# Gate and up for 256 tokens: three 256-column products become a 512- and a 256-column one, and the work behind them moves between engines

## The chip, the core and the metric

One core of a Trainium2 chip runs one program. Its engines are TensorE (PE; its weight loads are PEld), VectorE (DVE), ScalarE (ACT), GpSimd (POOL) and SyncE (SP, which issues the loads). Each works through its own queue of instructions in the order in which they are written, and waits on semaphores that other engines raise. The metric is device time in microseconds (us), the median of some executions; less is better.

## The reference

Two blocks over 256 tokens of 1024 features, each with two layers. The second block works on the 256 tokens and on 256 context tokens beside them, and scales, shifts and gates its rows by a modulation that a matrix makes from one condition vector for the tokens and one for the context (`c`, `c_ctx`). Cut to what the change touches:

```
def swiglu_ffn(h, w_in, w_out):                       # 1024 -> 2 x 2816 -> 1024
    gate, up = jnp.split(h @ w_in, 2, axis=-1)
    return (jax.nn.silu(gate) * up) @ w_out

def first_block(x, ...):
    for l in range(DEPTH):
        x = x + FFN_RESID * swiglu_ffn(rms_norm(x, ffn1_norm[l]), ffn1_w_in[l], ffn1_w_out[l])
        ...                                           # mixers: attention, scan, gmlp
        x = x + FFN_RESID * swiglu_ffn(rms_norm(x, ffn2_norm[l]), ffn2_w_in[l], ffn2_w_out[l])

def second_block(x, c, ctx, c_ctx, w_mod, b_mod, ...):
    for i in range(DEPTH):
        ml = (s_c @ w_mod[i] + b_mod[i]).reshape(-1, 3, 3, D)
        mc = (s_cc @ w_mod[i] + b_mod[i]).reshape(-1, 3, 3, D)
        ...                                           # ffn, mixer, ffn, modulated by ml and mc
```

Everything is float32.

## The kernel before

**Precision.** A product of two float32 matrices is made from three products of a shorter format: each operand x is split into a high part xh and a low part xl = x - xh, and `mm3` (lines 549 to 551) sums high x high, low x high and high x low in one bank of PSUM, the memory into which TensorE writes. The weights are split while they stream in. A *slab* of 1 MB (`raw`, three buffers) is loaded by SyncE; it falls into two *parts* of 128x1024. For each part ScalarE makes the high part `whi` (line 1139) and VectorE the low part `wlo` (line 1625). Four buffers hold `whi` and `wlo`, so the split of part i waits until TensorE has used part i - 4. `until` and `ahead` put these splits into the queues of ScalarE and VectorE in a fixed place: ahead of the work on slab s stand the splits up to three parts past it.

**An ffn.** There are eight: f1 and f2 of each layer of the first block and g2 of the last layer take 256 tokens, three others (g1 of both layers, g2 of the first) 512. In time: f1 0, mixers, f2 0, f1 1, mixers, f2 1, then the 512-token ones, and g2 1 last. Gate and up run in 11 *groups*; group g is a gate slab and an up slab of 256 features each. For 256 tokens a slab is 2 parts x 8 chunks of 128 inputs, with `mm3` on 256 columns (the tokens) for each: 48 products, 96 in a group, 1056 in an ffn. Then a group's rest:

- ScalarE: silu of the gate bank into `sg` (line 1238), two `whi`, later `hh`, the high part of the hidden rows (line 1249), two `whi`;
- VectorE: `sg` times the up bank (line 1799), then `hl`, the low part (line 1807).

`down` multiplies `hh` and `hl` with the second matrix in parts of 12 products of 512 columns.

**Modulation.** The two vectors x matrix products of the second block are spread over the ffn before they are needed. A *step* multiplies 128 rows of the matrix with a condition's 128 numbers and adds them up in `macc` (line 1754), once for each of the two conditions (`who`): two VectorE instructions of 128x1024. Eight steps make one of 18 parts, which TensorE then sums (line 562), ScalarE copies (line 1227) and TensorE turns (line 570). `MOD_PARTS` says which ffn makes which parts, and `mod_point` at which *place* a step stands: place 2g is behind the splits ahead of gate slab g, place 2g + 1 is behind `hl` of group g, places from 22 on lie in `down`.

A `Ledger` numbers every event, so that a wait for an event (`e.at`) names the semaphore and the value; `new` hands out the eight banks of PSUM in rings and waits for the last reader of a bank.

Of the kernel before, what the change touches and what calls it, by code (L numbers as in the profile page):

```python
# [12 lines left out]
P = 128  # L13
# [15 lines left out]
SHORT, LONG = (0, 1, 2, 3), (4, 5, 6, 7)  # L29
ALL, TURNED, VALUES = tuple(range(8)), (4, 5), (6, 7)  # L30
NRAW = 3
# [7 lines left out]
def tile_order(name, T):  # L39
# [4 lines left out]
MOD_PARTS = {("f1", 0): (0, 1), ("f2", 0): (2, 3, 4), ("f1", 1): (5, 6), ("f2", 1): (7, 8),  # L44
             ("g1", 0): (9, 10, 11), ("g2", 0): (12, 13, 14), ("g1", 1): (15, 16, 17)}


def mod_point(name, n, i):

    if name[0][0] == "g":  # L50
        return 1 + i // 2
    if name == ("f1", 0):
        return 6 + 5 * i // 4
    return 4 + 11 * i // 8 if n == 2 else 2 + i
# [17 lines left out]
            "probs": "pr npr", "probs_kept": "npT", "attended_hi": "yna", "scan": "cv dte expE expc st wexp", "squares": "ssa xn qkq"},  # L72
# [4 lines left out]
            "residual": "X X3 sgg nt Y Yg", "mean_square": "ms", "gate_cols": "gcol", "norm_cols": "aff wT"},  # L77
# [6 lines left out]
class Ledger:  # L84
# [187 lines left out]
def build(nc, w, consts, out, known):  # L272
# [3 lines left out]
    with ExitStack() as ctx:  # L276
# [3 lines left out]
        def place(name, shape, dt=F32, off=None):  # L280
# [4 lines left out]
            if off is None:  # L285
# [24 lines left out]
        xT = {512: (place("xTh", [P, KD, 512], F32R), place("xTl", [P, KD, 512], F32R)),  # L310
              256: (place("xTh256", [P, KD, 256], F32R, off=R0), place("xTl256", [P, KD, 256], F32R, off=R0 + 8 * KB))}
# [16 lines left out]
        sg = arena("sg", [P, 2, 512], 88 * KB)  # L328
        mraw = [arena(f"mraw{i}", [P, 2, D], (28 + 8 * i) * KB) for i in range(2)]
# [77 lines left out]
        bank = [ctx.enter_context(nc.psum_tensor(f"bank{i}", [P, 512], F32)) for i in range(BANKS)]  # L407
# [126 lines left out]
        def _(pe):  # L534
            e = Signals(L, "pe")

            def new(*key, ring=ALL):

                u = ring[L.units[ring] % len(ring)]
# [13 lines left out]
            def mod_sums(name, at):  # L553

                if (name, at) in mods.sums:
                    c = mods.sums[name, at]
                    pe.wait_ge(*e.at("mod_step", c, KD - 1))
                    ps = new("modp", c)
                    for half in range(2):
                        for who in range(2):  # L560
                            o = 64 * half + 32 * who
                            m = pe.matmul(ps[o:o + 32, :], ones[:, 0:32], macc[c % 2][:, who, 512 * half:512 * half + 512],  # L562
                                          start=True, stop=True, skip_group_check=True)
                    m.then_inc(*e.inc("modp", c))
# [35 lines left out]
            def feature_major(key, T, units, xh, xl, norm=None, ring=ALL):  # L600
# [19 lines left out]
            def rows_by(key, name, ps, xh, xl, k0, total, parts=None, hidden=None, norm=None, ring=ALL):  # L620
# [23 lines left out]
            def rows_by_tile(keys, name, ps, xh, xl, k0, total, ring=ALL, ahead_of_tile=lambda t: None):  # L644
# [23 lines left out]
            def token_major(keys, name, tiles, xh, xl, by_tile=0, ring=ALL, norm=None, ahead_of_tile=lambda t: None):  # L668
# [9 lines left out]
            def turn_in(name, T, ready):  # L678
# [6 lines left out]
                for tiles in groups:  # L685
                    for half in range(2):
                        ks = range(4 * half, 4 * half + 4)
                        if len(ps) < KD:
                            ps += [new("turn", name, k) for k in ks]
# [7 lines left out]
            def turn_y(name, src, chunks, T, ready, ring=ALL):  # L697
# [21 lines left out]
            def ffn(name, T):  # L719
                turn_in(name, T, ("xn", name))  # L720
                for g in range(GROUPS):
                    for half, part in enumerate(("gate", "up")):
                        if g == 9 and half == 1 and name in GATES_OF:
                            gate_row(GATES_OF[name])
                        feature_major((name, part, g), T, [(part, name, g, i) for i in range(T // 256)], *xT[T],
                                      norm=name if g + half == 0 else None)
                        if name == ("f1", 0) and g + half == 0:
                            turn_parameters()
                        mod_sums(name, 2 * g + half)
# [1923 lines left out]
```

## Time and profile before

| | |
|---|---|
| time, median of 3 runs (lowest to highest) | 3223.52 us (3222.69 to 3224.70) |
| span of the profiled execution | 3219.9 us |
| TensorE busy / its weight loads | 3158.0 us (98%) / 2716.0 us (84%) |
| VectorE, ScalarE, GpSimd busy | 1957.7 us (61%), 1304.9 us (41%), 129.7 us (4%) |
| loaded from memory | 493.09 MB, 153 GB/s over the span |

The span is the time from the first to the last instruction of one profiled execution; what lies around it, 3.6 us to the median of the runs, is start and end. Busy time counts only the instructions that compute. Matmuls are pipelined, and the profile's duration of one reaches past the start of the next, so the time of one product in a stream is read from start to start.

### The profile page before, as it was taken

What the parts mean: (1) busy time and instruction counts of PE and PEld (TensorE: products, weight loads), DVE (VectorE), ACT (ScalarE), POOL (GpSimd) and SP (SyncE); (2) the same over time, 40 slices, a digit from 0 to 9 for tenths busy, and PEclk for the clock granted to TensorE, in tenths of its full rate; (3) what the DMA queues carried; (4) which work ended last, traced back from release to release, by engine and by line L of the source; (5) the groups of instructions that cost most, each with busy time, mean ns of one, the idle gap of its engine ahead of it and who ended that gap; (6) DMA issues with size and microseconds to landing.
All of it is one profiled execution on the core that took longest, in us unless ns stands there. A gap on an engine that the chain in (4) does not pass through costs nothing.

```text
span 3219.9 us, 43005 instructions
## 1 busy us (share of the span) xinstructions
PE 3158.0 (98%) x17310; PEld 2716.0 (84%) x17310; DVE 1957.7 (61%) x2697; ACT 1304.9 (41%) x1797; POOL 129.7 (4%) x160
## 2 busy tenths in 40 slices
PE   8999999999999999999999999999999999999998
PEld 8988889899888898888888888788887888887797
DVE  6868778777687686773344444766335743345655
ACT  5446644444466444322233332332223222245543
POOL 1000000000000000000000000300000000021000
PEclk9999999999999999999999999999999999999999
DMA  7765358666554675543322222254324533253354
GB/s 250 239 202 174 129 196 268 228 226 227 172 177 134 196 242 187 196 157 101 108 92 74 86 90 85 96 179 144 111 93 144 179 115 104 93 139 91 112 182 152
DMA packets 334911, 496.96 MB, mean 154 GB/s; under 512 B 11042, under 2 KB 221884, under 8 KB 334716
## 3 DMA queue, kind: packets, MB, share of 16 engines
q1 hardware_dynamic: 330652, 483.46, 45.6%
q0 software_dynamic: 4064, 10.77, 1.6%
q8 instruction: 139, 2.28, 0.3%
q14 instruction: 56, 0.46, 0.0%
HBM read 493.09 MB, written 1.10 MB: 153 GB/s over the span
## 4 chain that ended last, share of the span: by engine, by line
PE 94%; DVE 3%; issue 1%; ACT 1%; DMA 0%; POOL 0%; SPq 0%; DVEq 0%; POOLq 0%; ACTq 0%
PE bank L549 30%; PE bank L551 30%; PE bank L550 30%; PE bank L562 1%; PE bank L693 1%; DVE wlo L1625 1%; PE bank L708 0%; PE bank L978 0%; DMA raw<-in_w_in_dram 0%; DVE bank L2401 0%; DVE small L2397 0%; ACT npr L1573 0%; PE bank L570 0%; POOL small L2469 0%; PE bank L809 0%
## 5 line engine op out<-in xcount | busy, mean ns | idle before, releaser
L1625 DVE TENSOR_TENSOR wlo<-raw,whi 128x1024 fp32r<-128x1024 f32 (+1 forms) x780 | 936.0, 1213 | 908.8 <-ACT whi L1139 906.9
L1139 ACT ACTIVATE whi<-raw 128x1024 fp32r<-128x1024 f32 (+1 forms) x780 | 814.4, 1049 | 1115.7 <-PE bank L551 1105.1
L549 PE MATMUL bank<-xTh,whi 128*128 128x256 f32 (+1 forms) x3200 | 1045.6, 327 | 9.9 <-DVE xTl L1706 8.2
L550 PE MATMUL bank<-xTl,whi 128*128 128x256 f32 (+1 forms) x3200 | 1040.1, 325 | 0.0
L551 PE MATMUL bank<-xTh,wlo 128*128 128x256 f32 (+1 forms) x3200 | 1039.9, 325 | 0.0
L549 PEld LDWEIGHTS bank<-xTh,whi 128*128 128x128 f32 x3200 | 610.8, 191 | 72.9 <-issue 22.6
L551 PEld LDWEIGHTS bank<-xTh,wlo 128*128 128x128 f32 x3200 | 610.7, 191 | 49.6
L550 PEld LDWEIGHTS bank<-xTl,whi 128*128 128x128 f32 x3200 | 611.0, 191 | 47.9 <-issue 0.2
L549 PE MATMUL bank<-whi,hh 128*128 128x512 f32 x968 | 377.6, 390 | 0.0
L551 PE MATMUL bank<-whi,hl 128*128 128x512 f32 x968 | 376.7, 389 | 0.0
L550 PE MATMUL bank<-wlo,hh 128*128 128x512 f32 x968 | 376.6, 389 | 0.0
L1754 DVE SCALAR_TENSOR_TENSOR macc<-mraw,scc,macc 128x1024 f32<-128x1024 f32 x252 | 311.9, 1279 | 3.8
L549 PE MATMUL bank<-whi,xTh 128*128 128x512 f32 (+2 forms) x768 | 298.3, 388 | 2.3 <-DVE xTl L1719 1.3
L551 PE MATMUL bank<-whi,xTl 128*128 128x512 f32 (+2 forms) x768 | 294.7, 384 | 0.0
L550 PE MATMUL bank<-wlo,xTh 128*128 128x512 f32 (+2 forms) x768 | 294.5, 383 | 0.0
L549 PEld LDWEIGHTS bank<-whi,hh 128*128 128x128 f32 x968 | 181.7, 188 | 40.7 <-issue 3.4
L551 PEld LDWEIGHTS bank<-whi,hl 128*128 128x128 f32 x968 | 181.7, 188 | 38.2
L550 PEld LDWEIGHTS bank<-wlo,hh 128*128 128x128 f32 x968 | 181.7, 188 | 37.0
L1249 ACT ACTIVATE hh<-sg 128x512 fp32r<-128x512 f32 x121 | 76.5, 632 | 290.5 <-DVE sg L1799 290.5
L549 PEld LDWEIGHTS bank<-whi,xTh 128*128 128x128 f32 x768 | 144.3, 188 | 30.8 <-issue 4.2
L551 PEld LDWEIGHTS bank<-whi,xTl 128*128 128x128 f32 x768 | 144.1, 188 | 27.9
L550 PEld LDWEIGHTS bank<-wlo,xTh 128*128 128x128 f32 x768 | 144.3, 188 | 26.5
(353 smaller groups left out, 2350.7 us busy)
## 6 DMA issues: line engine op xcount, KB each, us to landing
raw<-in_ffn_w_in_dram SPq DMA_DIRECT2D x176, 1024.0 KB, 5.2
raw<-in_ffn_w_out_dram SPq DMA_DIRECT2D x80, 1024.0 KB, 5.1
mraw<-in_w_mod_dram SPq DMA_DIRECT2D x72, 1024.0 KB, 5.1
raw<-in_w_in_dram SPq DMA_DIRECT2D x44, 1024.0 KB, 5.1
raw<-in_ret_w_in_dram SPq DMA_DIRECT2D x24, 1024.0 KB, 5.1
raw<-in_w_branch_dram SPq DMA_DIRECT2D x12, 1024.0 KB, 5.0
raw<-in_nat_w_qkv_dram SPq DMA_DIRECT2D x12, 1024.0 KB, 5.1
raw<-in_ffn_w_out_dram SPq DMA_DIRECT2D x16, 512.0 KB, 3.6
```

What stands on the lines that cost most here:

```text
L549: pe.matmul(ps, lh, rh, start=start, stop=False, skip_group_check=True)
L550: pe.matmul(ps, lh, rl, start=False, stop=False, skip_group_check=True)
L551: return pe.matmul(ps, ll, rh, start=False, stop=stop, skip_group_check=True)
L562: m = pe.matmul(ps[o:o + 32, :], ones[:, 0:32], macc[c % 2][:, who, 512 * half:512 * half + 512], start=True, stop=True, skip_group_check= ...
L693: m = pe.transpose(ps[k][:, t * P:(t + 1) * P], xn[:, t, k * P:(k + 1) * P], ident)
L1139: nc.scalar.activation(hi, src, ACT.Copy).then_inc(*e.inc("hi", key, part))
L1249: A(hh[:, o:o + 512], sg[:, b, :], ACT.Copy).then_inc(*e.inc("hhi", name, g, i))
L1625: nc.vector.tensor_tensor(lo, src, hi.bitcast(F32), ALU.subtract).then_inc(*e.inc("lo", key, part))
L1754: m = STT(a, wk, s, a, ALU.mult, ALU.add) if k else TS(a, wk, s, None, ALU.mult)
```

## The change

For 256 tokens the high and the low part of the input stand side by side in one tile, `xT256` (128 x 8 x 2 x 256). One product of 512 columns takes `whi` against both, a second one of 256 columns takes `wlo` against the high part and is added to the second half of the same bank: two instructions instead of three, and each of the two parts of a slab now has a bank of its own (a pair of neighbouring banks). The two halves of a bank must then be added, since the result is their sum. ScalarE copies the low halves out of PSUM (`glow`, `ulow`), VectorE adds them to the high halves (into `sg` for gate, `us` for up), ScalarE takes silu of `sg` in place, GpSimd multiplies `us` by `sg` in place, and ScalarE and VectorE make `hh` and `hl` from `us`. The banks are handed out in new rings (pairs 0 to 5, `down` 2 to 5, modulation 6 and 7).

The modulation's parts are spread anew: f2 0 makes two instead of three, g1 1 four instead of three, and the steps stand at other places. The last four parts (from 14 on), which the context does not need, take one condition only.

```
-MOD_PARTS = {("f1", 0): (0, 1), ("f2", 0): (2, 3, 4), ("f1", 1): (5, 6), ("f2", 1): (7, 8),
-             ("g1", 0): (9, 10, 11), ("g2", 0): (12, 13, 14), ("g1", 1): (15, 16, 17)}
+MOD_PARTS = {("f1", 0): (0, 1), ("f2", 0): (2, 3), ("f1", 1): (4, 5), ("f2", 1): (6, 7),
+             ("g1", 0): (8, 9, 10), ("g2", 0): (11, 12, 13), ("g1", 1): (14, 15, 16, 17)}
+ROWS_ONLY = 14
...
     if name[0][0] == "g":
-        return 1 + i // 2
-    if name == ("f1", 0):
-        return 6 + 5 * i // 4
-    return 4 + 11 * i // 8 if n == 2 else 2 + i
+        return 1 + i // 2 if n == 3 else 1 + 3 * i // 8
+    return 6 + 4 * i // 3 if name == ("f1", 0) else 1 + 5 * i // 3
...
+            def mm2(ps, k, wh, wl):
+
+                x = xT256[:, k, :, :].rearrange("p a t -> p (a t)")
+                pe.matmul(ps[:, :], wh[:, k, :], x, start=k == 0, stop=False, skip_group_check=True)
+                return pe.matmul(ps[:, 256:512], wl[:, k, :], xT256[:, k, 0, :], start=False, stop=k == KD - 1,
+                                 skip_group_check=True)
...
+            def feature_pairs(key, u, norm=None):
...
+                for mc, k in order:
+                    if norm and mc == 0:
+                        pe.wait_ge(*e.at("xT", norm, k))
+                    if mc not in w:
+                        w[mc] = split_ready(key, mc)
+                        ps[mc] = new(*u, mc, ring="pairs")
+                    m = mm2(ps[mc], k, *w[mc])
...
+            def low_half(dst, part, name, g, stage, summed):
+
+                act.wait_ge(*e.at(part, name, g))
+                if g:
+                    act.wait_ge(*e.at(summed, name, g - 1))
+                A(dst.rearrange("p (m t) -> p m t", m=2), halves_of(part, name, g)[1], ACT.Copy).then_inc(*e.inc(stage, name, g))
...
+                    if T == 256:
+                        ahead(until, (name, "gate", g))
+                        low_half(glow, "gate", name, g, "glow", "gsum")
+                        act.wait_ge(*e.at("gsum", name, g))
+                        A(sg[:, g % 2, :], sg[:, g % 2, :], ACT.Silu).then_inc(*e.inc("sg", name, g, 0))
...
                     ahead(until, (name, "up", g))
+                    if T == 256:
+                        low_half(ulow, "up", name, g, "ulow", "usum")
...
+            def summed(dst, low, part, name, g, kept, stage):
+
+                dve.wait_ge(*e.at(kept, name, g))
...
+                TT(dst.rearrange("p (m t) -> p m t", m=2), halves_of(part, name, g)[0],
+                   low.rearrange("p (m t) -> p m t", m=2), ALU.add).then_inc(*e.inc(stage, name, g))
...
                     mod_steps(name, 2 * g)
+                    if T == 256:
+                        summed(sg[:, g % 2, :], glow, "gate", name, g, "glow", "gsum")
                     ahead(until, (name, "up", g))
-                    for i in range(per):
+                    if T == 256:
+                        summed(us[:, g % 2, :], ulow, "up", name, g, "ulow", "usum")
+                    for i in range(per if T == 512 else 0):
...
+            def products(name):
+
+                for g in range(GROUPS):
...
+                    pool.wait_ge(*e.at("sg", name, g, 0))
+                    pool.wait_ge(*e.at("usum", name, g))
+                    nc.gpsimd.tensor_tensor(us[:, g % 2, :], us[:, g % 2, :], sg[:, g % 2, :], ALU.mult)\
+                        .then_inc(*e.inc("ht", name, g, 0))
```

How the order of instructions moves is seen in one group of f2 0. ScalarE's queue before, one group from the splits behind `hh` to the next `hh` (the wait of each instruction stands in brackets: `pe_gate` is a finished gate slab, `dve_ht` the product):

```order
L1139 ACTIVATE whi_55<-raw_49 128x1024 [waits pe_up,raw0_landed]
L1139 ACTIVATE whi_52<-raw_50 128x1024 [waits pe_used,raw1_landed]
L1238 ACTIVATE sg<-bank 128x512 [waits dve_hidden,pe_gate]
L1139 ACTIVATE whi_53<-raw_50 128x1024 [waits pe_gate,raw1_landed]
L1139 ACTIVATE whi_54<-raw_51 128x1024 [waits pe_used,raw2_landed]
L1249 ACTIVATE hh<-sg 128x512 [waits dve_ht]
```

and now:

```order
L1193 ACTIVATE whi_55<-raw_49 128x1024 [waits pe_up,raw0_landed]
L1193 ACTIVATE whi_52<-raw_50 128x1024 [waits pe_used,raw1_landed]
L1288 ACTIVATE glow<-bank 128x512 [waits dve_sums_kept,pe_gate]
L1297 ACTIVATE sg<-sg 128x512 [waits dve_sums_kept]
L1193 ACTIVATE whi_53<-raw_50 128x1024 [waits pe_gate,raw1_landed]
L1193 ACTIVATE whi_54<-raw_51 128x1024 [waits pe_used,raw2_landed]
L1288 ACTIVATE ulow<-bank 128x512 [waits dve_sums_kept,pe_up]
L1318 ACTIVATE hh<-us 128x512 [waits pool_ht]
```

Before, silu read the bank as soon as TensorE was through; now the copy `glow` does, silu waits for VectorE's sum (`dve_sums_kept`), `ulow` comes in ahead of `hh`, and `hh` waits for GpSimd's product (`pool_ht`). The two `whi` behind silu and the two behind `hh` stand where they stood.

VectorE's queue before, over one group of f2 0 with two steps (an `L1754` pair is a modulation step):

```order
L1625 TENSOR_TENSOR wlo_59<-raw_49,whi_55 128x1024 [waits act_hi]
L1625 TENSOR_TENSOR wlo_56<-raw_50,whi_52 128x1024 [waits act_hi]
L1754 SCALAR_TENSOR_TENSOR macc_85<-mraw_84,scc,macc_85 128x1024 [waits dve_mod_step,mod1_landed]
L1754 SCALAR_TENSOR_TENSOR macc_85<-mraw_84,scc,macc_85 128x1024
L1625 TENSOR_TENSOR wlo_57<-raw_50,whi_53 128x1024 [waits act_hi]
L1625 TENSOR_TENSOR wlo_58<-raw_51,whi_54 128x1024 [waits act_hi]
L1799 TENSOR_TENSOR sg<-sg,bank 128x512 [waits pe_up,act_sg]
L1807 TENSOR_TENSOR hl<-sg,hh 128x512 [waits act_hhi,dve_ht]
L1754 SCALAR_TENSOR_TENSOR macc_85<-mraw_84,scc,macc_85 128x1024 [waits dve_mod_step,mod1_landed]
L1754 SCALAR_TENSOR_TENSOR macc_85<-mraw_84,scc,macc_85 128x1024
```

and now, over one group with one step and the start of the next:

```order
L1694 TENSOR_TENSOR wlo_59<-raw_49,whi_55 128x1024 [waits act_hi]
L1694 TENSOR_TENSOR wlo_56<-raw_50,whi_52 128x1024 [waits act_hi]
L1823 SCALAR_TENSOR_TENSOR macc_87<-mraw_86,scc,macc_87 128x1024 [waits dve_mod_step,mod1_landed]
L1823 SCALAR_TENSOR_TENSOR macc_87<-mraw_86,scc,macc_87 128x1024
L1859 TENSOR_TENSOR sg<-bank,glow 128x512 [waits act_lows_kept]
L1694 TENSOR_TENSOR wlo_57<-raw_50,whi_53 128x1024 [waits act_hi]
L1694 TENSOR_TENSOR wlo_58<-raw_51,whi_54 128x1024 [waits act_hi]
L1859 TENSOR_TENSOR us<-bank,ulow 128x512 [waits dve_hidden,act_lows_kept]
L1889 TENSOR_TENSOR hl<-us,hh 128x512 [waits act_hhi,pool_ht]
L1694 TENSOR_TENSOR wlo_59<-raw_51,whi_55 128x1024 [waits act_hi]
L1694 TENSOR_TENSOR wlo_56<-raw_49,whi_52 128x1024 [waits act_hi]
L1823 SCALAR_TENSOR_TENSOR macc_87<-mraw_86,scc,macc_87 128x1024 [waits dve_mod_step,mod1_landed]
```

The sum of gate stands between the step of the even place and the two `wlo` of the group's middle; the sum of up stands where the product stood, and `hl` waits for GpSimd and ScalarE instead of for VectorE's own product and ScalarE.

## Rows read from the trace of the kernel before

**Rows 1.** The profile's busy time by engine, and the chain that ended last.
```profile
PE 3158.0 (98%) x17310; PEld 2716.0 (84%) x17310; DVE 1957.7 (61%) x2697; ACT 1304.9 (41%) x1797; POOL 129.7 (4%) x160
...
PE 94%; DVE 3%; issue 1%; ACT 1%; DMA 0%; POOL 0%; SPq 0%; DVEq 0%; POOLq 0%; ACTq 0%
```

**Rows 2.** Windows: us, length, busy time by engine, granted clock, DMA share, GB/s.
```profile
500.00:520.00 20.00, 20.00 (x169) 20.00 (x169) 18.37 (x18) 8.86 (x12) 0.00 (x0) 1.00 0.81 262
2940.00:2960.00 20.00, 17.52 (x138) 12.29 (x136) 17.74 (x62) 14.39 (x34) 0.00 (x0) 1.00 0.08 24
```

**Rows 3.** TensorE's timeline: start, duration; f2 0, the last three rows from two `down`.
```profile
455.72 0.36 PE L549 MATMUL bank<-xTh,whi 128*128 128x256 f32 x1
...
577.02 0.28 PE L549 MATMUL bank<-xTh,whi 128*128 128x256 f32 x1
577.14 0.28 PE L550 MATMUL bank<-xTl,whi 128*128 128x256 f32 x1
...
585.30 0.40 PE L549 MATMUL bank<-whi,hh 128*128 128x512 f32 x1
...
2400.25 0.39 PE L549 MATMUL bank<-whi,hh 128*128 128x512 f32 x1
...
2400.93 0.39 PE L549 MATMUL bank<-whi,hh 128*128 128x512 f32 x1
```

**Rows 4.** ScalarE's timeline in f2 0; in brackets idle time and who ended it.
```profile
502.86 0.63 ACT L1249 ACTIVATE hh<-sg 128x512 fp32r<-128x512 f32 x1 [2.55 <-DVE sg L1799]
503.39 1.04 ACT L1139 ACTIVATE whi<-raw 128x1024 fp32r<-128x1024 f32 x1
...
507.82 0.60 ACT L1238 ACTIVATE sg<-bank 128x512 f32<-128x512 f32 x1 [1.76 <-PE bank L551]
508.32 1.06 ACT L1139 ACTIVATE whi<-raw 128x1024 fp32r<-128x1024 f32 x1
...
522.28 1.06 ACT L1139 ACTIVATE whi<-raw 128x1024 fp32r<-128x1024 f32 x1 [1.39 <-PE bank L551]
```

**Rows 5.** VectorE's timeline in f2 0; x2 is two instructions.
```profile
502.13 0.69 DVE L1799 TENSOR_TENSOR sg<-sg,bank 128x512 f32<-128x512 f32 x1
503.59 0.69 DVE L1807 TENSOR_TENSOR hl<-sg,hh 128x512 fp32r<-128x512 f32 x1 [0.77 <-ACT hh L1249]
504.20 2.47 DVE L1754 SCALAR_TENSOR_TENSOR macc<-mraw,scc,macc 128x1024 f32<-128x1024 f32 x2
506.59 2.35 DVE L1625 TENSOR_TENSOR wlo<-raw,whi 128x1024 fp32r<-128x1024 f32 x2
508.86 2.47 DVE L1754 SCALAR_TENSOR_TENSOR macc<-mraw,scc,macc 128x1024 f32<-128x1024 f32 x2
...
520.38 1.41 DVE L1754 TENSOR_SCALAR macc<-mraw,scc 128x1024 f32<-128x1024 f32 x2
...
523.38 1.23 DVE L1625 TENSOR_TENSOR wlo<-raw,whi 128x1024 fp32r<-128x1024 f32 x1 [0.45 <-ACT whi L1139]
```

**Rows 6.** The timeline around a GpSimd instruction: VectorE, GpSimd, then GpSimd, ScalarE.
```profile
451.02 0.16 DVE L1655 SCALAR_TENSOR_TENSOR small<-small 128x1 f32<-128x1 f32 x1
...
451.26 0.56 POOL L2469 TENSOR_TENSOR small<-small,cols 128x1 f32<-128x1 f32 x1 [80.09 <-DVE small L1655]
...
452.92 0.56 POOL L2469 TENSOR_TENSOR small<-small,cols 128x1 f32<-128x1 f32 x1 [1.10 <-DVE small L1655]
453.50 0.72 ACT L1164 ACTIVATE xn<-X,small 128x512 f32<-128x512 f32 x1 [0.25 <-POOL small L2469]
```

**Rows 7.** GpSimd's and VectorE's timeline where both work on 512-token rows.
```profile
2051.21 1.29 POOL L2552 TENSOR_TENSOR Y<-Y,gbm 128x512 f32<-128x512 f32 x1
...
2054.69 2.27 POOL L2552 TENSOR_TENSOR Y<-Y,gbm 128x512 f32<-128x512 f32 x1
...
2051.32 4.50 DVE L1625 TENSOR_TENSOR wlo<-raw,whi 128x1024 fp32r<-128x1024 f32 x2
```

More of the change, by code:

```diff
@@ L561, in mod_sums @@
                             o = 64 * half + 32 * who
-                            m = pe.matmul(ps[o:o + 32, :], ones[:, 0:32], macc[c % 2][:, who, 512 * half:512 * half + 512],
+                            m = pe.matmul(ps[o:o + 32, :], ones[:, 0:32], macc[c % 2][:, who if who in whos_of(c) else 0, 512 * half:512 * half + 512],
                                           start=True, stop=True, skip_group_check=True)
@@ L688, in turn_in @@
                         if len(ps) < KD:
-                            ps += [new("turn", name, k) for k in ks]
+                            ps += [new("turn", name, k, ring="turns" if T == 256 or name == ("g1", 0) else "all") for k in ks]
                         for t in tiles:
@@ L720, in ffn @@
                 turn_in(name, T, ("xn", name))
+                L.units["pairs"] = 0
+                if name == ("g1", 0):
+                    L.units["all"] = 0
                 for g in range(GROUPS):
@@ L756, in mixers, with project @@
                 nm = ("mx", l)
[L758 to L759 removed]
+                def project(name, units, norm=None, ring="all"):
+                    token_major([((name, l), 0), ((name, l), 1)], units, range(2), *xT[256], norm=norm, ring=ring)
                 def gate_banks(br, n):
[L762 removed]
+                    return {t: new("gp", l, br, n, t, ring="long" if br else "all") for t in range(2)}
                 def gate_part(br, n, ps, part):
@@ L786, in scan_sums @@
                     m.then_inc(*e.inc("csp", l, c))
-                    ps = new("cbp", l, c, ring=TURNED if c else ALL)
+                    ps = new("cbp", l, c, ring="turned" if c else "all")
                     for g in range(2):
@@ L795, in scan_inside @@
                     pe.wait_ge(*e.at("MT", l, c))
-                    ps = new("yd", l, c, ring=SHORT if c else ALL)
+                    ps = new("yd", l, c, ring="short" if c else "all")
                     for h in range(8):
@@ L945, in mixers @@
                 for n in range(2):
-                    wo[n] = {t: new("wop", l, n, t, ring=SHORT) for t in range(2)}
+                    wo[n] = {t: new("wop", l, n, t, ring="short") for t in range(2)}
                     rows_by((("wo", l, n), 0), ("wop", l, n), wo[n], *xT[256], 0, 8)
@@ L1041, in pair_scores @@
                 p, t = divmod(i, 2)
-                ps = [new("nsp", i, s, ring=SHORT) for s in range(2)]
+                ps = [new("nsp", i, s, ring="short") for s in range(2)]
                 for half in range(2):
@@ L2530, in _, with steps @@
                 norm(("f2", l), 256)
+                products(("f2", l))
+            def steps(name):
+                for at in range(34):
+                    mod_steps(name, at)
             def gate_rows_out(l):
@@ L2537, in _ @@
             norm(("g1", 0), 512)
+            steps(("g1", 0))
             gate_rows_out(0)
```

140 lines of the change are left out of this document (90 added, 50 removed).

## The prediction

> **What bounds the kernel now.** I read the engines' shares and the chain first: TensorE is busy for 98% of the span and the chain lies on it for 94% [rows 1]. So time can be won only by giving TensorE less to do, and is lost as soon as anything keeps it waiting. In the stretch of f2 0 from 500 to 520 us it has no gap (20.00 of 20.00), while VectorE is busy for 18.37 of 20.00: a second engine stands close behind [rows 2]. Then the timeline of TensorE gives two prices. A 256-column product starts every 0.120 us and a 512-column one every 0.2267 us (0.68 for three) [rows 3]. The columns alone would take 106.7 and 213.3 ns at the 2.4 GHz that the granted clock of 1.00 means, so each instruction carries about 13.3 ns that does not grow with its columns. Gate and up of f2 0 last from 455.72 to 585.30 us, 129.6 us [rows 3]: 1056 products make 126.7, and the modulation sums of TensorE the other 2.9.
>
> Last the timelines of ScalarE and VectorE in one group of f2 0, from which I take start-to-start times, since neighbouring rows of an engine overlap a little [rows 4, 5]:
> - `whi` to the `wlo` made from it 1.10 us (522.28 to 523.38); two `wlo` in a row 2.27 (506.59 to 508.86);
> - a 512-wide sum or product on VectorE to the ScalarE instruction behind it 0.73 (502.13 to 502.86); `hh` to `hl` 0.73 (502.86 to 503.59);
> - `hh` to the next `whi` 0.53, silu to the next `whi` 0.50;
> - `hl` to what follows it 0.61; one modulation step (two `macc`) 2.39 (504.20 to 506.59), the first step of a part 1.41.
>
> **The change on TensorE.** A pair (512 and 256 columns) costs 0.2267 + 0.120 = 0.3467 where three products cost 0.360: 13.3 ns less. An ffn of 256 tokens has 22 × 16 = 352 pairs: 122.0 us for 126.7, a gain of 4.7; in the five ffn 23.5. No row shows the two widths in alternation. If the smaller one loaded its weights unseen and took its 106.7 of columns alone, an ffn would gain another 4.7; if every pair cost as three do, nothing. I take the middle, which is the rows' own price.
>
> The Trainium skill (TensorE: Matmul & The Clock Gate, "Wait — 56ns, not 53.3ns?") gives a warm stream about 2.5 ns over the columns for each matmul, where the rows here show 13.3. By that rule an estimate for a pair is 2.5 ns less than three products, 0.9 us for an ffn, and speaks against the change; the row decides.
>
> **The change on the other engines.** The order of instructions says what a group of the new kernel does, and the rows of before give the durations. ScalarE copies the low half and must then wait for VectorE's sum before silu; the next two `whi` stand behind silu. VectorE's two `wlo` stand behind those. The product goes to GpSimd, and ScalarE's `hh`, with the next two `whi` behind it, waits for that. So the conversions of one group form one closed chain:
> - sum of up to GpSimd: 0.69 [rows 5], and 0.08 for the hand-over (451.02 + 0.16 to 451.26) [rows 6]; the product 1.29, the price of a 128x512 product that has the memory to itself [rows 7]; 0.02 to ScalarE (452.92 + 0.56 to 453.50) [rows 6]. To the start of `hh`: 2.08;
> - `hh` to `whi` 0.53, `whi` to `wlo` 1.10, two `wlo` 2.27, sum of gate to silu 0.73, silu to `whi` 0.50, to `wlo` 1.10, two `wlo` 2.27, and the next sum of up.
>
> That is 10.58 us for a group, whatever TensorE does. TensorE needs 32 × 0.3467 = 11.09. Without modulation the chain just keeps up, with 0.51 to spare, and g2 1, which has no modulation, gains its 4.7.
>
> The four other ffn (f1 0, f2 0, f1 1, f2 1) have modulation steps, and these stand where the chain passes: at place 2g between the `wlo` and the sum of gate, at 2g + 1 between `hl` and the `wlo`. At an even place a step adds its full 2.39 (a first one 1.41). At an odd place `wlo` starts 0.73 + 0.61 + 2.39 = 3.73 after `hh` instead of 0.53 + 1.10 = 1.63, so it adds 2.10 (a first one 1.12). Neither place lies in the chain's gaps, in which VectorE waits for GpSimd and ScalarE. For f2 0, f1 1 and f2 1 the formula 1 + 5i // 3 puts twelve steps ahead of the last up slab: at 2, 4, 6, 12, 16 (5 × 2.39), 14 (1.41), 7, 9, 11, 17, 19 (5 × 2.10) and 1 (1.12), together 25.0. A copy of a modulation row behind silu adds 0.5.
>
> So, counted from the end of the first gate slab: the first sum of up comes at 5.55 (its slab) + 0.73 and a hand-over of 0.1 = 6.4; ten groups later, at 6.4 + 105.8 + 25.0 + 0.5 = 137.7, the last. The `wlo` of the last part of up starts 2.27 + 0.73 + 0.50 + 1.10 + 2.27 = 6.87 ahead of that, at 130.8. Another 1.2 for it and 2.77 for eight pairs: TensorE is through at 134.8. With the first slab's 5.55 that is 140.4 against 129.6, 10.8 more. Then `down`: the step at place 21 lets the fourth `wlo` there start at 137.7 + 2.08 + 3.73 = 143.5 and end at 144.7, wanted at 134.8 + 3 × 2.72 = 143.0 (a part is twelve 512-column products): 1.7 more. Together 12.5 for each of the three. f1 0 starts its steps at place 6: eleven ahead of the end, 23.0 and the copy's 0.5, less a lead of 2.7 that the conversions have until then and 7 × 0.51 that TensorE's slower pace gives back, 17.2 over TensorE's 122.0 and 1 us of its sums. I set that against the 129.6 of f2 0, whose products are as many: 10.6, and with 2.1 in `down` much the same 12.7.
>
> Sum: 3 × 12.5 + 12.7 - 4.7 = 45.5. The profiled execution's span is 3219.9, so 3265.4; the median shown lies 3.6 above it: **3269 us, 1.4% slower**.
>
> Nothing else is priced. ScalarE's own work in a group (four `whi`, two copies, silu, `hh`) is about 6.7 of 11 us. Loads were at 0.81 of the queues' time in the busiest stretch [rows 2] and now have more time for each slab. The modulation that moves to g1 1 falls on stages of 512 tokens, where VectorE works half as much for each step as before.
>
> **The bounds.** GpSimd's product took 1.29 undisturbed and 2.27 when VectorE ran beside it; there two `wlo` took 4.50 instead of 2.35 [rows 5, 7]. I take 1.29: between the sum of up and `hl` VectorE has nothing to run. At 2.27 the chain would be 11.56: ten groups × 0.98 × 4 ffn = 39 more, and g2 1 loses 5 instead of winning 4.7. On the other side, hand-overs that are 0.5 shorter in a group give back 4 × 10 × 0.5 = 20.
>
> The Trainium skill (SBUF — State Buffer, "SBUF: two separate sides") says that VectorE instructions with two SBUF inputs and GpSimd lock each other out for whole instructions. The trace agrees (2.27 for 1.29); here it would cost only if the two met.
>
> **The rivals.**
> - *The conversions stay ahead* (faster). VectorE's work in a group is 4 × 1.135 + 3 × 0.61 + some 2.8 of modulation = 9.2 us, under TensorE's 11.09, and before it carried 18.37 of 20.00 without one gap. If lead and gaps took the steps in, TensorE would remain the bound: 3223.5 - 23.5 = 3200. It would need a chain of 11.09 where I get 10.58 + 2.5 = 13.1; a price 2.0 us too high in every group decides. Against it: the order leaves no choice to an engine. 9 in 100; a case between, about as fast as before, 6 in 100.
> - *GpSimd's product is disturbed* (slower than forecast): 3269 + 39 + 10 = 3318. For it speak only rows with another neighbour [rows 7]. 8 in 100.
> - *TensorE's clock falls in the gaps.* From 2940 to 2960 it was idle for 12% and the clock stayed at 1.00 [rows 2]; the gaps here are of that share. 2 in 100, beyond the range.
> - *My forecast*: 75 in 100, with a range of its own of 3245 to 3295.
>
> **Range.** 3230 to 3305 leaves out the faster case and most of the disturbed one. A measurement of this kernel can tell about 0.2% (6 us) from no change. Faster 0.10, same 0.06, slower 0.84.
>
> **What would show it.** Right: `sg` of silu waits for the sum, and `whi` comes behind it; TensorE's idle time in the four ffn with modulation is some 15 us each, released by `wlo`, and none in g2 1, which is 4 to 5 us shorter; a stretch from `usum` to `usum` is near 10.6 without a step and 2.1 to 2.4 longer with one. Wrong: 128 pairs in less than 44 us all through f2 0 (the conversions kept up), a `us` product of over 1.5 us (disturbed), a pair far from 0.347, or VectorE waiting for modulation loads.

## The result, and the profile after

| | before | changed |
|---|---|---|
| time, median of 4 runs each (lowest to highest) | 3223.64 us (3222.69 to 3224.70) | 3295.47 us (3292.79 to 3297.75) |
| ratio, 95% interval | | 1.0226 (1.0211 to 1.0240) |
| span of the profiled execution | 3219.9 us | 3295.2 us |

2.3% slower, where 3269 (1.4%) was forecast and 3230 to 3305 given as the range (3245 to 3295 for the forecast's own case, which the measurement just passes). First the page of the changed kernel: busy time by engine, and the chain that ended last, by engine and by line.

```profile
PE 3172.7 (96%) x15550; PEld 2631.5 (80%) x15550; DVE 1948.5 (59%) x2720; ACT 1351.0 (41%) x1907; POOL 200.2 (6%) x215
...
PE 77%; DVE 14%; ACT 3%; issue 3%; POOL 2%; DMA 0%; SPq 0%; DVEq 0%; ACTq 0%; POOLq 0%
PE bank L567 23%; PE bank L569 22%; PE bank L568 22%; DVE wlo L1694 6%; DVE macc L1823 4%; PE bank L623 3%; ACT whi L1193 2%; POOL us L2558 2%; PE bank L624 2%; DVE us L1859 1%; DVE sg L1859 1%; ACT hh L1318 1%; PE bank L738 1%; PE bank L753 0%; PE bank L582 0%
```

Beside [rows 1]: the chain that set the end lies on TensorE for 77% of the span instead of 94%, and the lines that it runs over beside it are the conversions, the modulation steps, the two sums, `hh` and GpSimd's product. The three lines of TensorE that lead (L567 to L569) are the stages that still use three products. No engine is overloaded: VectorE is busy for less of the span than before.

The windows of the changed kernel (length, busy time of TensorE, its weight loads, VectorE, ScalarE, GpSimd, granted clock, DMA share, GB/s): two from f2 0, one from g2 1.

```profile
500.00:520.00 20.00, 19.50 (x110) 16.55 (x109) 15.62 (x17) 8.00 (x11) 1.29 (x1) 1.00 0.62 203
540.00:560.00 20.00, 16.42 (x93) 13.81 (x92) 14.87 (x15) 9.56 (x14) 1.28 (x1) 1.00 0.49 162
3130.00:3150.00 20.00, 20.00 (x115) 17.38 (x114) 11.70 (x13) 10.02 (x14) 2.57 (x2) 1.00 0.63 202
```

Where [rows 2] has no gap on TensorE in f2 0, it is now idle for 3.58 us of 20 (540 to 560), and VectorE, ScalarE and the loads have room too: nobody is full, each waits for the next. g2 1, without modulation, has no gap.

One group of f1 1, from VectorE's, ScalarE's and GpSimd's timelines (start, duration; in brackets the idle time before and who ended it).

```profile
735.25 0.68 DVE L1859 TENSOR_TENSOR us<-bank,ulow 128x512 f32<-128x512 f32 x1
738.14 0.69 DVE L1889 TENSOR_TENSOR hl<-us,hh 128x512 fp32r<-128x512 f32 x1 [2.20 <-ACT hh L1318]
739.02 2.36 DVE L1694 TENSOR_TENSOR wlo<-raw,whi 128x1024 fp32r<-128x1024 f32 x2 [0.19 <-ACT whi L1193]
741.29 2.48 DVE L1823 SCALAR_TENSOR_TENSOR macc<-mraw,scc,macc 128x1024 f32<-128x1024 f32 x2
743.68 0.68 DVE L1859 TENSOR_TENSOR sg<-bank,glow 128x512 f32<-128x512 f32 x1
746.01 2.36 DVE L1694 TENSOR_TENSOR wlo<-raw,whi 128x1024 fp32r<-128x1024 f32 x2 [1.65 <-ACT whi L1193]
748.29 0.68 DVE L1859 TENSOR_TENSOR us<-bank,ulow 128x512 f32<-128x512 f32 x1
```

```profile
737.40 0.63 ACT L1318 ACTIVATE hh<-us 128x512 fp32r<-128x512 f32 x1 [3.03 <-POOL us L2558]
737.94 2.00 ACT L1193 ACTIVATE whi<-raw 128x1024 fp32r<-128x1024 f32 x2
...
744.40 0.63 ACT L1297 ACTIVATE sg<-sg 128x512 f32<-128x512 f32 x1 [3.99 <-DVE sg L1859]
744.94 1.99 ACT L1193 ACTIVATE whi<-raw 128x1024 fp32r<-128x1024 f32 x2
```

```profile
723.04 1.29 POOL L2558 TENSOR_TENSOR us<-us,sg 128x512 f32<-128x512 f32 x1 [12.80 <-DVE us L1859]
736.08 1.29 POOL L2558 TENSOR_TENSOR us<-us,sg 128x512 f32<-128x512 f32 x1 [11.75 <-DVE us L1859]
749.12 1.29 POOL L2558 TENSOR_TENSOR us<-us,sg 128x512 f32<-128x512 f32 x1 [11.75 <-DVE us L1859]
761.89 1.28 POOL L2558 TENSOR_TENSOR us<-us,sg 128x512 f32<-128x512 f32 x1 [11.48 <-DVE us L1859]
774.64 1.30 POOL L2558 TENSOR_TENSOR us<-us,sg 128x512 f32<-128x512 f32 x1 [11.47 <-DVE us L1859]
789.81 1.29 POOL L2558 TENSOR_TENSOR us<-us,sg 128x512 f32<-128x512 f32 x1 [13.87 <-DVE us L1859]
```

Read them in order of start: sum of up 735.25, product 736.08, `hh` 737.40, `whi` 737.94, the two `wlo` 739.02, the step 741.29, sum of gate 743.68, silu 744.40, `whi` 744.94, `wlo` 746.01, and the next sum of up 748.29. Each starts when the one before it in this list is through, and where its engine had idled, the bracket names that one. That is the closed chain (the circle, below). GpSimd's starts give its period: 13.04 us with a step at an even place (736.08 to 749.12), 12.75 to 12.77 with one at an odd place, 15.17 with both (774.64 to 789.81). Take away 2.39, 2.10 or both: 10.65 to 10.68 us for the chain itself.

TensorE waits for this circle: it takes up a part only when the part's `whi` and `wlo` are both there (`split_ready`). Its timeline, and VectorE's beside it, behind the group shown above:

```profile
752.95 0.28 PE L624 MATMUL bank<-xT,wlo 128*128 128x256 f32 x1
755.50 0.47 PE L623 MATMUL bank<-xT,whi 128*128 128x512 f32 x1 [2.27 <-issue]
```

```profile
751.78 2.48 DVE L1823 SCALAR_TENSOR_TENSOR macc<-mraw,scc,macc 128x1024 f32<-128x1024 f32 x2
754.18 2.35 DVE L1694 TENSOR_TENSOR wlo<-raw,whi 128x1024 fp32r<-128x1024 f32 x2
```

A step holds up the first of the two `wlo`, which takes 1.2 us from 754.18, and TensorE goes on 0.1 us behind its end. The profile names no releaser for this wait (`issue`); the times and the code do. Ahead of its 512-column products TensorE is idle for 16.7, 12.5, 13.6 and 10.9 us in the four ffn with modulation, near the 15 forecast, and for 1.5 us, nearly all at its start, in g2 1.

So where are the 75.3 us between the two profiled executions? Gate and up of an ffn, from the start of its first product to that of the first product of `down` (from TensorE's timelines), with the experiments below, by their numbers:

| us | f1 0 | f2 0 | f1 1 | f2 1 | g2 1 |
|---|---|---|---|---|---|
| before | 128.8 | 129.6 | 128.4 | 128.9 | 126.8 |
| changed | 152.0 | 143.1 | 142.9 | 141.8 | 124.9 |
| half steps (2) | 139.2 | 128.8 | 129.5 | 129.4 | 124.4 |
| product on VectorE (3) | 145.3 | 136.4 | 135.8 | 135.3 | 125.7 |
| parts ahead (4) | 136.8 | 126.2 | 126.3 | 126.4 | 123.4 |
| parameters later (5) | 140.7 | 142.9 | 142.8 | 141.8 | 126.6 |
| all of it together (7) | 125.1 | 126.6 | 126.1 | 126.1 | 124.9 |

In the changed kernel `down` is another 2.1, 1.4, 1.9 and 1.8 us longer in the first four. With gate and up, f1 0 lost 25.3 us and the next three 46.0 (14.9, 16.4, 14.7); g2 1 won 1.9; the rest of the program lost 5.9.

### The profile page after: what moved, and what is told of

Same layout as the page of the kernel before. It is cut to its first block, busy times and chain, and to the rows that moved or that the text cites. A ratio compares the mean times of both kernels' runs of the same rounds, so it can differ in the third digit from the quotient of the medians.

```text
span 3295.2 us, 39772 instructions
## 1 busy us (share of the span) xinstructions
PE 3172.7 (96%) x15550; PEld 2631.5 (80%) x15550; DVE 1948.5 (59%) x2720; ACT 1351.0 (41%) x1907; POOL 200.2 (6%) x215
## 4 chain that ended last, share of the span: by engine, by line
PE 77%; DVE 14%; ACT 3%; issue 3%; POOL 2%; DMA 0%; SPq 0%; DVEq 0%; ACTq 0%; POOLq 0%
PE bank L567 23%; PE bank L569 22%; PE bank L568 22%; DVE wlo L1694 6%; DVE macc L1823 4%; PE bank L623 3%; ACT whi L1193 2%; POOL us L2558 2%; PE bank L624 2%; DVE us L1859 1%; DVE sg L1859 1%; ACT hh L1318 1%; PE bank L738 1%; PE bank L753 0%; PE bank L582 0%
## 5 line engine op out<-in xcount | busy, mean ns | idle before, releaser
L623 PE MATMUL bank<-xT,whi 128*128 128x512 f32 x1760 | 639.5, 406 | 55.2 <-issue 29.9
L567 PE MATMUL bank<-xTh,whi 128*128 128x512 f32 (+1 forms) x1312 | 509.4, 388 | 7.5 <-DVE xTl L1775 7.4
L569 PE MATMUL bank<-xTh,wlo 128*128 128x512 f32 (+1 forms) x1312 | 505.1, 385 | 0.0
L568 PE MATMUL bank<-xTl,whi 128*128 128x512 f32 (+1 forms) x1312 | 505.0, 385 | 0.0
L624 PE MATMUL bank<-xT,wlo 128*128 128x256 f32 x1760 | 499.0, 284 | 0.0
L567 PE MATMUL bank<-whi,hh 128*128 128x512 f32 x968 | 377.9, 390 | 6.4 <-DVE wlo L1694 6.4
L569 PE MATMUL bank<-whi,hl 128*128 128x512 f32 x968 | 376.8, 389 | 0.0
L624 PEld LDWEIGHTS bank<-xT,wlo 128*128 128x128 f32 x1760 | 338.7, 192 | 0.0
L567 PEld LDWEIGHTS bank<-xTh,whi 128*128 128x128 f32 x1312 | 247.4, 189 | 66.7 <-issue 16.5
L569 PEld LDWEIGHTS bank<-xTh,wlo 128*128 128x128 f32 x1312 | 247.2, 188 | 49.4
L568 PEld LDWEIGHTS bank<-xTl,whi 128*128 128x128 f32 x1312 | 247.4, 189 | 48.3 <-issue 0.2
L567 PEld LDWEIGHTS bank<-whi,hh 128*128 128x128 f32 x968 | 181.7, 188 | 49.2 <-issue 11.7
L569 PEld LDWEIGHTS bank<-whi,hl 128*128 128x128 f32 x968 | 181.7, 188 | 37.9
L567 PE MATMUL bank<-whi,xT 128*128 128x512 f32 (+2 forms) x448 | 175.0, 391 | 2.2 <-DVE xT L1788 1.2
L569 PE MATMUL bank<-whi,xT 128*128 128x512 f32 (+2 forms) x448 | 171.5, 383 | 0.0
```

Source lines behind the costliest of these rows:

```text
L567: pe.matmul(ps, lh, rh, start=start, stop=False, skip_group_check=True)
L568: pe.matmul(ps, lh, rl, start=False, stop=False, skip_group_check=True)
L569: return pe.matmul(ps, ll, rh, start=False, stop=stop, skip_group_check=True)
L623: pe.matmul(ps[:, :], wh[:, k, :], x, start=k == 0, stop=False, skip_group_check=True)
L624: return pe.matmul(ps[:, 256:512], wl[:, k, :], xT256[:, k, 0, :], start=False, stop=k == KD - 1, skip_group_check=True)
```

## The experiments

**Theory:** conversions, sums, silu, product and `hh` wait for each other around the engines in the order in which they stand in the queues, and each modulation step lengthens that circle. **Rivals:** the new spread costs by itself; TensorE is slower (pair or clock); GpSimd's product is what costs; VectorE has too much to do.

### 1. The new spread alone, in the kernel before

```diff
-MOD_PARTS = {("f1", 0): (0, 1), ("f2", 0): (2, 3, 4), ...
+MOD_PARTS = {("f1", 0): (0, 1), ("f2", 0): (2, 3), ...
+    return 6 + 4 * i // 3 if name == ("f1", 0) else 1 + 5 * i // 3
```

> The kernel before with the new spread of the modulation parts alone; gate and up as they were. Chain theory (the loss comes from the conversions of gate and up, which form one closed chain that takes each modulation step in): here the conversions run ahead of TensorE as before, so the time stays at 3223 us within 0.2% (3217 to 3230). Rival, the spread itself costs (twelve steps where there were fewer, in each ffn of 256 tokens): 3240 or more, a good part of the 72 us.

3228.62 us, ratio 1.0019 (1.0009 to 1.0028). The theory's case: the same steps at the same places cost 5 us (3 to 9 by the interval) where the conversions run ahead. The rival, a good part of the 72 us, is out; the 5 us are in the changed kernel too.

### 2 and 3. Half a step; the product on VectorE

```diff
 def whos_of(c):
-    return range(1 if c >= ROWS_ONLY else 2)
+    return range(1)
```

> The changed kernel with one of the two products of every modulation step left out (the second condition's sums are not computed), so that a step costs VectorE 1.2 us where it cost 2.39. Chain theory: every step in the chain gives back about 1.2 us, some 12 in each of four ffn, as long as the chain stays above TensorE: 3295 falls by 35 to 50, to 3245 to 3260. Rival, TensorE itself is slower (the price of a pair, a lower clock) or GpSimd's product is what costs: no change, 3290 to 3300.

The second condition's sums are left out, so that a step is one instruction on VectorE where it was two. 3236.94 us, ratio 1.0048 (1.0033 to 1.0063), 58.5 less than the changed kernel. GpSimd's timeline of this run, two periods:

```profile
702.58 1.30 POOL L2558 TENSOR_TENSOR us<-us,sg 128x512 f32<-128x512 f32 x1 [10.56 <-DVE us L1859]
714.44 1.29 POOL L2558 TENSOR_TENSOR us<-us,sg 128x512 f32<-128x512 f32 x1 [10.56 <-DVE us L1859]
726.01 1.28 POOL L2558 TENSOR_TENSOR us<-us,sg 128x512 f32<-128x512 f32 x1 [10.28 <-DVE us L1859]
```

11.86 and 11.57 for 13.04 and 12.76: each period is shorter by half a step (1.18 and 1.19). f2 0, f1 1 and f2 1 lost nothing to speak of against before, f1 0 still 10.4. The total fell by 9 us more than the 35 to 50 expected: the four gate and up gave back 52.9 (the table) and their `down` another 4.9, which the expectation had left out.

```diff
                         summed(us[:, g % 2, :], ulow, "up", name, g, "ulow", "usum")
+                        dve.wait_ge(*e.at("sg", name, g, 0))
+                        dve.wait_ge(*e.at("usum", name, g))
+                        TT(us[:, g % 2, :], us[:, g % 2, :], sg[:, g % 2, :], ALU.mult).then_inc(*e.inc("ht", name, g, 0))
...
-                    nc.gpsimd.tensor_tensor(us[:, g % 2, :], us[:, g % 2, :], sg[:, g % 2, :], ALU.mult)\
-                        .then_inc(*e.inc("ht", name, g, 0))
```

> The changed kernel with the product of up and silu on VectorE right behind the sum of up, GpSimd without work there. Chain theory: the product takes about 0.7 us where GpSimd's 1.29 and a hand-over of 0.8 stood between the sum and the product's end, so a group is 0.7 to 1.2 us shorter where the chain is the bound: 40 groups, 30 to 45 us less, 3250 to 3265. Rival, VectorE's total of work is the bound: some 0.6 us more of work in each group, 3295 to 3320.

3266.04 us, ratio 1.0137 (1.0122 to 1.0152), 29.4 less, just short of the 30 to 45 expected. VectorE's timeline:

```profile
718.05 0.68 DVE L1859 TENSOR_TENSOR us<-bank,ulow 128x512 f32<-128x512 f32 x1
718.84 0.69 DVE L1878 TENSOR_TENSOR us<-us,sg 128x512 f32<-128x512 f32 x1
...
730.46 0.68 DVE L1859 TENSOR_TENSOR us<-bank,ulow 128x512 f32<-128x512 f32 x1
```

From sum to sum 12.41 for 13.04 in a group with an even step. VectorE has more to do and the kernel is faster: its total of work was not the bound.

### 4. One more part converted ahead

```diff
                         low_half(glow, "gate", name, g, "glow", "gsum")
+                        until(slabs.part_index[(name, "gate", g), 1] + NSPLIT)
                         act.wait_ge(*e.at("gsum", name, g))
...
                         low_half(ulow, "up", name, g, "ulow", "usum")
+                        until(slabs.part_index[(name, "up", g), 1] + NSPLIT)
...
                         summed(us[:, g % 2, :], ulow, "up", name, g, "ulow", "usum")
+                    if T == 256:
+                        until(slabs.part_index[(name, "up", g), 1] + NSPLIT)
```

The first stands ahead of silu and the second ahead of `hh` on ScalarE, the third ahead of `hl` on VectorE.

> The changed kernel with one more slab half converted ahead of silu and one ahead of the copies of the product, in ScalarE's and VectorE's queues; nothing else moved. Chain theory: what stands between silu and the product no longer holds up the next slab, the closed chain is cut to some 8.8 us and the even and odd steps fill gaps: 3225 to 3245. Rival, the sum of VectorE's work or TensorE's own price of a pair is the bound, not the order: 3285 to 3300. If GpSimd's product now meets VectorE's work it takes 2.0 us or more instead of 1.29.

3229.40 us, ratio 1.0019 (1.0010 to 1.0029), 66 less; nothing but the order in two queues was changed. VectorE's timeline of this run, and GpSimd's:

```profile
515.03 0.68 DVE L1861 TENSOR_TENSOR us<-bank,ulow 128x512 f32<-128x512 f32 x1
515.63 1.22 DVE L1696 TENSOR_TENSOR wlo<-raw,whi 128x1024 fp32r<-128x1024 f32 x1
518.76 0.69 DVE L1893 TENSOR_TENSOR hl<-us,hh 128x512 fp32r<-128x512 f32 x1 [1.92 <-ACT hh L1320]
```

```profile
504.24 2.14 POOL L2562 TENSOR_TENSOR us<-us,sg 128x512 f32<-128x512 f32 x1 [9.48 <-DVE us L1861]
515.86 2.14 POOL L2562 TENSOR_TENSOR us<-us,sg 128x512 f32<-128x512 f32 x1 [9.48 <-DVE us L1861]
527.20 2.14 POOL L2562 TENSOR_TENSOR us<-us,sg 128x512 f32<-128x512 f32 x1 [9.21 <-DVE us L1861]
```

A `wlo` now runs while the product does. The period is 11.62 and 11.34 us, near TensorE's own need (32 pairs at 0.347 to 0.353 us are 11.1 to 11.3), although the product takes 2.14 instead of 1.29.

### 5. The parameters of f1 0 later

```diff
-                    if name == ("f1", 0):
+                    if name == ("f1", 0) and g == 0:
                         parameters(g)
...
                         down_ahead(until, name, n, d)
+                        if name == ("f1", 0) and n == 0 and d:
+                            parameters(d)
```

> The changed kernel with the small parameter work (sines, decay and gain columns) of f1 0 moved out of its gate and up into its down product. Chain theory, with the parameter instructions counted as links of the chain: some 11 us of them stand between the copies of the low half and the sum of gate, so f1 0 loses 11 us less and the time is 3280 to 3288. Rival, f1 0's larger loss comes from a lower clock or the start of the kernel: no change, 3292 to 3299.

3290.89 us (3284.15 to 3291.71), ratio 1.0206 (1.0192 to 1.0220), 4.6 less and short of the expectation; the two intervals overlap, so the whole time alone would not show it. Gate and up of f1 0 did what the theory says, 140.7 for 152.0, 11.3 less. `down` took 2.4 of it back (65.9 for 63.5), and g2 1 was 1.8 longer in that execution, where the granted clock was 0.59 in its first 6 us (3093 to 3099) and 1.00 in those of the changed kernel. The rows that were in the chain, VectorE in f1 0 of the changed kernel:

```profile
88.47 2.36 DVE L1694 TENSOR_TENSOR wlo<-raw,whi 128x1024 fp32r<-128x1024 f32 x2 [0.19 <-ACT whi L1193]
90.75 0.16 DVE L1945 TENSOR_SCALAR lgs<-lgs 128x8 f32<-128x8 f32 x1
...
94.43 2.48 DVE L1823 SCALAR_TENSOR_TENSOR macc<-mraw,scc,macc 128x1024 f32<-128x1024 f32 x2
96.83 0.68 DVE L1859 TENSOR_TENSOR sg<-bank,glow 128x512 f32<-128x512 f32 x1
```

3.68 us of instructions on 8 and 16 columns (90.75 to 94.43, eighteen of them) stand between `wlo` and the sum of gate, ahead of the step.

### 6 to 8. The pieces together

```diff
-                    mod_steps(name, 2 * g)
                     if T == 256:
                         summed(sg[:, g % 2, :], glow, "gate", name, g, "glow", "gsum")
+                    mod_steps(name, 2 * g)
```

The eighth is the fourth with this edit; the sixth has the product on VectorE as well; the seventh also the parameters in `down`.

> The fourth experiment with only the even modulation step moved behind the sum of gate, the product still on GpSimd. If the step ahead of the sum still holds silu and the product up, the time falls by 3 to 10 us from 3229; if the conversions are ahead anyway, it stays within 3226 to 3232.

3214.68 us, ratio 0.9979 (0.9968 to 0.9989): 14.7 less than the fourth, more than expected. The step ahead of the sum had still held things up.

> The fourth experiment (slab halves converted ahead) with the product on VectorE and the even modulation step behind the sum of gate. If the disturbance that the fourth run showed (a product of 2.13 us on GpSimd beside VectorE) still costs time there, or VectorE's order does, the time falls below that run's 3229, to 3213 to 3222. If TensorE alone is the bound now, it stays at 3226 to 3232.

3210.44 us, ratio 0.9961 (0.9947 to 0.9975), just past the expected 3213: the product on VectorE is worth another 4 us.

> The sixth experiment with the parameter work in the down product as in the fifth. If all conversions stay ahead, TensorE is the bound with a pair at 0.3527 us where three products took 0.360: 2.6 us for each of five ffn, 12 less than before, and 5 more from the stages of 512 tokens that the new spread lengthens: 3212 to 3219. Rival, the gain of a pair is lost elsewhere on TensorE: 3222 to 3230, as before.

3209.56 us, ratio 0.9958 (0.9946 to 0.9971): 0.4% faster than the kernel before, and below the 3212 to 3219 expected. Its page and its window in f2 0:

```profile
PE 3145.5 (98%) x15550; PEld 2620.6 (82%) x15550; DVE 1986.4 (62%) x2775; ACT 1363.5 (43%) x1905; POOL 129.1 (4%) x160
```

```profile
500.00:520.00 20.00, 20.00 (x115) 17.32 (x114) 17.90 (x20) 11.48 (x15) 0.00 (x0) 1.00 0.64 215
```

TensorE has no gap again, and VectorE carries 17.90 of 20 without holding it up: the work fits, the order of the changed kernel did not. Moving the parameters added nothing that can be told from the sixth.

### 9 and 10. TensorE's order of widths

```diff
-            def mm2(ps, k, wh, wl):
+            def mm2(ps, k, wh, wl, run=1):
...
+                for j in ks:
+                    x = xT256[:, j, :, :].rearrange("p a t -> p (a t)")
+                    pe.matmul(ps[:, :], wh[:, j, :], x, start=j == 0, stop=False, skip_group_check=True)
+                for j in ks:
+                    m = pe.matmul(ps[:, 256:512], wl[:, j, :], xT256[:, j, 0, :], start=False, stop=j == KD - 1,
+                                  skip_group_check=True)
...
-                order = [(mc, k) for mc in range(2) for k in range(KD)]
+                run = 1 if norm else 2
+                order = [(mc, k) for mc in range(2) for k in range(0, KD, run)]
```

This is the ninth, on top of the seventh; in the tenth `run` is 8.

> The seventh experiment with TensorE's order in gate and up changed: two 512-column products, then the two 256-column ones that go with them. In the alternation a pair costs 0.3527 us (0.235 after the large one, 0.118 after the small one) where a run of each width shows 0.2267 and 0.120, 0.3467 together. If it is the change of width that costs, only half of the changes are left and a pair falls to 0.350: 1 us in each of five ffn, 3204 to 3208 for 3210. If a large product costs 0.235 here for another reason (its place in PSUM, its operand), nothing changes: 3208 to 3212.

> The same with eight 512-column products and then eight 256-column ones (a whole half slab). If the change of width costs, a pair is at 0.347 to 0.348 and five ffn win 8 to 10 us: 3200 to 3204. If it does not, 3208 to 3212 as in the seventh.

3208.32 us (0.9955, 0.9942 to 0.9967) and 3208.98 us (0.9957, 0.9945 to 0.9970), both as the seventh (3209.56), as the expectations have it for the case that the change of width does not cost. TensorE's timeline in g2 1 of the tenth, and of the fourth, which alternates:

```profile
3049.84 2.00 PE L625 MATMUL bank<-xT,whi 128*128 128x512 f32 x8
3051.68 1.12 PE L627 MATMUL bank<-xT,wlo 128*128 128x256 f32 x8
3052.63 2.00 PE L625 MATMUL bank<-xT,whi 128*128 128x512 f32 x8
```

```profile
3059.70 0.39 PE L623 MATMUL bank<-xT,whi 128*128 128x512 f32 x1
3059.93 0.28 PE L624 MATMUL bank<-xT,wlo 128*128 128x256 f32 x1
...
3061.43 0.39 PE L623 MATMUL bank<-xT,whi 128*128 128x512 f32 x1
```

2.79 us for eight pairs, 0.349 each, in runs of eight; 0.346 in alternation (1.73 for the five pairs from 3059.70). The alternation is not what costs; my reason for the 0.353 is gone.

### 11 and 12. The spread of before, in the changed kernel and in the seventh

```diff
-MOD_PARTS = {("f1", 0): (0, 1), ("f2", 0): (2, 3), ...
+MOD_PARTS = {("f1", 0): (0, 1), ("f2", 0): (2, 3, 4), ...
```

> The changed kernel with the modulation spread of before (all modulation computed for both conditions). Chain theory: f1 1 and f2 1 now have 16 steps instead of 12 ahead of the end of gate and up, at some 2.25 us each, f1 0 one more, f2 0 as many as now; some 20 us more there, less 4 that the stages of 512 tokens give back: 3305 to 3318. Rival, the steps are taken up by gaps and their number does not matter: 3288 to 3298.

3319.81 us, ratio 1.0298 (1.0282 to 1.0314), 24 more, just past the expectation. But I had read the table wrongly: f2 0, with three parts, gets the additional steps (18 ahead of the end, 2 + i, for 12), and f1 1 and f2 1 keep twelve. Gate and up say so: f2 0 155.2 for 143.1, f1 1 142.9 and f2 1 141.8 as in the changed kernel. Six steps cost 12.1 us, 2.0 each, near the 2.10 to 2.39 of the chain; f1 0, with one step more, took 153.4 for 152.0; `down` of the three lost some 4 more each.

> The seventh experiment with the modulation spread of before. The new spread alone made the kernel before 5 us slower (g1 1 and the mixers). If that holds here too, 3204 to 3207 for 3210; if the third modulation part in f2 0, on top of its sums and products, makes VectorE the bound there, 3210 to 3225.

3212.38 us (3205.30 to 3215.18), ratio 0.9961 (0.9949 to 0.9974): no difference from the seventh that could be told. Eighteen steps in f2 0 cost nothing there (125.8), where gate and up took 25.6 more than before in the eleventh. So VectorE is not the bound there, the case for which 3210 to 3225 was expected.

## Why the prediction came out as it did

The mechanism was right, and the experiments show it: the loss goes when the circle is opened (4), shrinks by what one link loses (2, 3), grows with the number of steps (11), and the same steps are free where there is no circle (1, 12). Two rivals fell: GpSimd's product was never disturbed (1.28 to 1.30 in the rows above), and the conversions did not stay ahead; the third, the clock, holds for a small part: the granted clock over the span was 0.996 before and 0.992 after, by an estimate from these shares and the spans some 13 us of TensorE's time at the most, and the fourth run gave back 66 of the 72 us at 0.994. The 75.3 us of the span against the 45.5 forecast, by the steps of the prediction:

- **"10.58 us for a group."** 10.65 measured; most of the difference is the hand-over from VectorE to GpSimd, 0.15 (735.25 + 0.68 to 736.08) for the 0.08 that a 128x1 instruction had given. With the 25.0 for twelve steps and the copy, ten groups were to take 131.3 us from the first sum of up to the last; they took 132.0 to 132.4.
- **"the first sum of up comes at ... 6.4"** behind the first gate slab, so at 11.95 of the stage; it came at 13.4 (f2 0), 13.6 (f1 1) and 12.5 (f2 1). Here is the clock: the windows of the changed kernel at the start of f1 1 and of f2 1 (the granted clock stands behind GpSimd's zero):

```profile
694.50:700.50 6.00, 5.95 (x27) 5.20 (x28) 5.00 (x9) 3.78 (x8) 0.00 (x0) 0.79 0.88 314
1151.50:1157.50 6.00, 6.00 (x35) 5.21 (x35) 4.71 (x8) 4.16 (x8) 0.00 (x0) 1.00 0.86 314
```

  Where the granted clock was 0.79 in the mean, part of the time at 1.2 and not at 2.4 GHz, the first sum was a microsecond later than where it was 1.00; f2 0 had 0.83 in its first 6 us (483.3 to 489.3) and was late too. TensorE had been busy for 2.05 and 2.16 of the 4.00 us ahead of the two, so these rows don't tell why it fell in the one alone. With the baselines of f1 1 and f2 1, which I took at 129.6 instead of 128.4 and 128.9, and `down` (1.4 to 1.9 for 1.7), that makes the 46.0 for the forecast 37.5: 8.5 us.
- **"f1 0 ... the same 12.7."** This step failed by most: 25.3, 12.6 more. I counted modulation steps and let the conversions lead until place 6. I left out the parameter instructions in the same queue, which delay the sum of gate from the second group on; the fifth run moved them and got 140.7 for gate and up, where the prediction's working without them gives 140.2 (129.6 + 10.6).
- **"A pair 0.3467."** Not a fixed price. Five ffn were to win 23.5 on TensorE alone; the seventh run, whose TensorE has no gap any more, wins 13.7 (the sum of its row in the table against before). In g2 1 of the changed kernel, TensorE's timeline has three pairs in 1.06 us (3147.70 to 3148.76), 0.353 each, hence 1.9 us won there and not 4.7 (2.8 of the miss):

```profile
3147.70 0.40 PE L623 MATMUL bank<-xT,whi 128*128 128x512 f32 x1
3147.93 0.28 PE L624 MATMUL bank<-xT,wlo 128*128 128x256 f32 x1
3148.05 0.40 PE L623 MATMUL bank<-xT,whi 128*128 128x512 f32 x1
...
3148.76 0.40 PE L623 MATMUL bank<-xT,whi 128*128 128x512 f32 x1
```

  All through that stage every third pair takes 0.361 and the two others 0.349 and 0.350 (from the trace's starts). The fourth run had 0.346 to 0.347 for every pair, with the same instructions in the same stage. The 256-column product keeps its 0.12, the 512-column one takes 0.23 to 0.24 instead of 0.2267. What sets that is open; it is not the alternation, and it is not the order of the instructions: the sixth and the seventh run have the same ones in g2 1, and took 0.3467 and 0.353. The Trainium skill (TensorE: Matmul & The Clock Gate, "Wait — 56ns, not 53.3ns?") gives each product some 2.5 ns over its columns, by which, as an estimate, a pair would save 2.5 ns against three products; it saves 7 to 14 in these two.
- **"The modulation that moves to g1 1"** was priced at nothing, as were the mixers. Outside the five ffn 5.9 us went: g1 1 took 1.7 more, as in the first run with the spread alone, and nothing more in the eleventh, which has the spread of before: this is the spread's. g1 0 took 1.3 more, and here too the clock was low, where before it was 1.00 (1289 to 1295); in the runs without such a fall g1 0 took what it took before:

```profile
1362.70:1369.50 6.80, 6.80 (x25) 5.43 (x24) 6.69 (x14) 6.53 (x13) 0.00 (x0) 0.76 1.04 395
```

  The rest, 2.9 and mostly in two of the mixers, I can't place.

12.6 + 8.5 + 2.8 + 5.9 is the miss of 29.8. All four go the same way: the range held because it was wide enough for them, and not because the terms were right one by one.

## What to carry to other kernels

When work is handed between in-order engines, add up the circle (from one instruction back to the same one of the next round) beside each engine's busy time; the longest of these is the period, and the busy shares here (59%, 41%, 6%) said nothing of it. Everything in the queue between two links is part of the circle, down to eighteen instructions on 8 and 16 columns. The cure is order and not speed: one more conversion ahead of each wait gave back 66 us and made GpSimd's product slower.

## What the hardware showed beyond that

GpSimd's product met VectorE in the fourth run: it took 2.14 us for 1.29, while the `wlo` that had started 0.23 us ahead of it kept its 1.22. In [rows 7] GpSimd had started first, and there VectorE was the slower one (4.50 for two `wlo`). The Trainium skill (SBUF — State Buffer, "SBUF: two separate sides") says that whichever of the two starts first holds the pair of ports for its whole instruction and the other waits; both cases agree with it. So the order in which two engines meet decides which of them pays.
